# A transformer stack with a routed mixture of experts: the last block's tokens moved to partitions

### What does this kernel compute?

```
def rmsnorm_2(x, g):
    xf = x.astype(jnp.float32)
    y = xf * lax.rsqrt(jnp.mean(xf * xf, axis=-1, keepdims=True) + NORM_EPS)
    return (y * g.astype(jnp.float32)).astype(x.dtype)

# h = rmsnorm_2(x, ffn_norm); x = x + hierarchical_moe(h, ...); out = rmsnorm_2(x, final_norm)
def hierarchical_moe(h, w_rg, b_rg, w_re, b_re, w_g, w_u, w_d):
    hf = h.reshape(T, D)
    g_logits = (hf @ w_rg + b_rg).astype(jnp.float32)          # 4 groups
    g_sel = jnp.argmax(g_logits, axis=-1)
    p_group = ...                                              # softmax over groups, at g_sel
    e_logits = (jnp.einsum('td,gde->tge', hf, w_re) + b_re)    # 8 experts in each group
    e_in = ...                                                 # those of the chosen group
    top_vals, top_idx = lax.top_k(e_in, EXPERT_TOPK)           # 2
    weight = p_group * jax.nn.softmax(top_vals, axis=-1)
    ...
    # each token's row goes through its two experts:
    #   (jax.nn.silu(xb @ w_g[e]) * (xb @ w_u[e])) @ w_d[e]
    # and is added up with its weights
```

### What does the change do?

x is no longer normed in transposed form ahead of the router. TensorE turns x itself, pair of feature tiles by pair, right after the output units, and takes the router's logits from x with weights scaled by `ffn_norm`; each token's root mean square is then a number of its partition. The high and low parts of the turned rows (`htok_hi`, `htok_lo`) are scaled by it when they leave PSUM, x itself is kept in token form in `xT`'s memory (`xtok`), and `ffn_norm` is applied when the gathered rows leave PSUM. The scatter has tokens on partitions, its outputs leave PSUM in halves, and the final norm works by token with the weights `g_rows` on all partitions. The down weights of expert 0 are loaded ahead of its gate and up weights, and the down weights of the last expert are split into slot 0's tiles.

```
@@ tensor: after output units 28, 29
-            for u in (30, 31):
-                linear("blk2", u, "x_ready", b=2 + u % 2)
-            norm_sums()
-            own(7)
...
+            def turn_pair(pr):
+                pe.wait_ge(sem("x_ready"), 4 * norms[0] + pr + 1)
+                for k in (2 * pr, 2 * pr + 1):
+                    for t in range(2):
+                        b, o = (4 + t, k * P) if pr < 2 else (4 + pr, t * T + (k % 2) * P)
+                        mm = pe.transpose(ps[:, b, o:o + P], xT[:, k, t * P:(t + 1) * P], ident)
+                if pr:
+                    mm.then_inc(sem("x_turned"), 1)
+                for k in (2 * pr, 2 * pr + 1):
+                    for t in range(2):
+                        mm = pe.matmul(ps[:, 0, 64 * t:64 * t + NG + NE], xT[:, k, t * P:(t + 1) * P], wrout[:, k, :],
+                                       start=(k == 0 and t == 0), stop=(k == KT - 1), skip_group_check=True)
+                return mm
+            linear("blk2", 30, "x_ready", b=2)
+            turn_pair(0)
+            turn_pair(1)
+            linear("blk2", 31, "x_ready", b=3)
+            turn_pair(2)
+            turn_pair(3).then_inc(sem("logits_ready"), 1)
...
             wait("picked")
-            wait("htok_split", 2)
+            wait("htok_split", 4)
+            wait("x_kept", 4)
@@ scalar: the same stretch
-            norm((1, 2, 0))
             refill(1)
-            for j in range(2):
-                wait("h_turned")
+            refill(2)
+            act.activation(tok[:, 16:17], eps, ACT.Sqrt)
+            refill(0)
+            for piece in range(3):
+                wait("x_turned")
                 for t in range(2):
-                    copy(htok_hi[:, t, j * 512:(j + 1) * 512], ps[:, 2 * t + j, :]).then_inc(sem("htok_high"), 1)
+                    src = ps[:, 4 + t, :] if piece == 0 else ps[:, 5 + piece, t * T:(t + 1) * T]
+                    o, n = (512 * t, 512) if piece == 0 else (512 * (piece + 1) + T * t, T)
+                    ins = act.activation(waste[0][:, o:o + n], src, ACT.Square, accum_out=squares[:, t, piece:piece + 1])
+            ins.then_inc(sem("token_squares"), 1)
+            wait("token_totals")
+            act.activation(roots_, totals, ACT.Sqrt, bias=eps[:, 0:1], scale=1.0 / D).then_inc(sem("token_roots"), 1)
+            wait("token_rs")
+            for half in range(2):
+                for t in range(2):
+                    copy(by_block(token_half(htok_hi, t, half)), turned(t, half), rs[:, t:t + 1]).then_inc(sem("htok_high"), 1)
+            refill(1)
+            wait("logits_ready")
+            for half in range(2):
+                for t in range(2):
+                    if t == 0 or half == 0:
+                        wait("htok_split", 2 if half else 1)
+                    copy(by_block(token_half(xtok, t, half)), turned(t, half)).then_inc(sem("x_kept"), 1)
...
             for k in range(KT):
                 wait("gathered")
-                copy(hhi[:, k, :], ps[:, k, 0:T])
-                copy(mhi[:, k, :], ps[:, k, T:2 * T]).then_inc(sem("gathered_high"), 1)
+                copy(hhi[:, k, :], ps[:, k, 0:T], gdeal[:, k:k + 1])
+                copy(mhi[:, k, :], ps[:, k, T:2 * T], gdeal[:, k:k + 1]).then_inc(sem("gathered_high"), 1)
@@ vector: the same stretch
-            norm(col("ffn_norm", 0, KT), None, final=True)
-            refill(1)
...
+            token_rstd(3)
             wait("logits_ready")
-            dve.tensor_copy(adarow[0:NG + NE, :], ps[0:NG + NE, 7, 0:T]).then_inc(sem("logits_copied"), 1)
...
+            for t in range(2):
+                ins = stt(logit[:, t, :], ps[:, 0, 64 * t:64 * t + NG + NE], rs[:, t:t + 1], brout[:, :], ALU.mult, ALU.add)
+            link(ins)
...
-            htok_low(1)
+            wait("htok_high", 4)
+            for half in range(2):
+                for t in range(2):
+                    htok_low(t, half)
...
             for t in range(2):
                 for b in range(NG):
-                    dve.tensor_scalar(pick[:, t, b, :], c_("iota"), before[:, t:t + 1], ghot[:, t, b:b + 1],
-                                      ALU.is_equal, ALU.mult)
-                ins = dve.tensor_scalar(pick[:, t, NG, :], c_("iota"), beyond[:, t:t + 1], None, ALU.is_equal)
+                    ins = dve.tensor_scalar(pick[:, t, b, :], c_("iota"), before[:, t:t + 1], ghot[:, t, b:b + 1],
+                                            ALU.is_equal, ALU.mult)
             ins.then_inc(sem("picked"), 1)
+            for t in range(2):
+                dve.tensor_scalar(pick[:, t, NG, :], c_("iota"), beyond[:, t:t + 1], None, ALU.is_equal)
+            refill(1)
@@ sync: weights of expert 0
-                for s, w in enumerate((a["w_exp_gate_2"], a["w_exp_up_2"], a["w_exp_down_2"])):
+                weights = (a["w_exp_gate_2"], a["w_exp_up_2"], a["w_exp_down_2"])
+                for s in ((2, 0, 1) if isinstance(e, int) and e == 0 else range(3)):
@@ the last expert's down weights, and a group's output
+            def last_down_high(e, p):
...
+                act.wait_ge(used[0], e + (b_moe[0] + 1))
+                copy(whi[0][:, :], weights_of(2, p)).then_inc(high[2], 1)
+            def last_down_low(e, p):
+                dve.wait_ge(high[2], e + (b_moe[2] + 1))
+                dve.tensor_tensor(wlo[0][:, :], weights_of(2, p), whi[0][:, :].bitcast(F32), ALU.subtract).then_inc(split[2], 1)
...
             def output_high(g):
-                act.wait_ge(used[2], b_moe[2] + (g + 1) * EG)
...
-                copy(y_hi[:, :].rearrange("p (b n) -> p b n", b=2), ps[:, 6:8, :]).then_inc(sem("y_high"), 1)
+                for half in range(2):
+                    if half:
+                        act.wait_ge(used[2], b_moe[2] + (g + 1) * EG)
+                    else:
+                        act.wait_ge(sem("y_half"), g + 1)
+                    copy(y_hi[:, half * 512:(half + 1) * 512], ps[:, 6 + half, :]).then_inc(sem("y_high"), 1)
...
@@ tensor: scatter
-                    for f in range(2):
...
-                        pe.matmul(o, y_hi[:, c], pickT[:, g, :], start=True, stop=False)
-                        mm = pe.matmul(o, y_lo[:, c], pickT[:, g, :], start=False, stop=True)
+                    c = slice(half * 512, (half + 1) * 512)
+                    o, to = ps[:, 3 + q % 3, :], pickT[:, g, t * P:(t + 1) * P]
+                    pe.matmul(o, to, y_hi[:, c], start=True, stop=False)
+                    pe.matmul(o, to, y_lo[:, c], start=False, stop=True).then_inc(sem("scattered"), 1)
@@ the final norm
-            norm()
-            wait("out_turned")
+            for pr in range(4):
+                half, t = divmod(pr, 2)
+                act.wait_ge(sem("x_added"), 4 * (NG - 1) + pr + 1)
+                ins = act.activation(waste[1][:, 512 * pr:512 * (pr + 1)], token_half(xtok, t, half), ACT.Square,
+                                     accum_out=squares[:, t, half:half + 1])
...
             for t in range(2):
-                ins = copy(xout[:, t, :].rearrange("p (b n) -> p b n", b=2), ps[:, 2 * t:2 * t + 2, :]).then_inc(sem("out_ready"), 1)
+                piece = token_half(xout, t, 0)
+                copy(piece, piece, rs[:, t:t + 1]).then_inc(sem("out_early"), 1)
...
+            for t in range(2):
+                o, x, g = weighed_by_g(t, 0)
+                dve.tensor_tensor(o, x, g, ALU.mult).then_inc(sem("x_weighed"), 1)
+            token_rstd(2)
+            for t in range(2):
+                o, x, g = weighed_by_g(t, 1)
+                stt(o, x, rs[:, t:t + 1], g, ALU.mult, ALU.mult).then_inc(sem("out_late"), 1)
```

More of the change, by code:

```diff
@@ L203, in build @@
         wrout = sb("wrout", [P, KT, NG + NE])
-        brout = sb("brout", [1, NG + NE])
+        brout = sb("brout", [P, NG + NE])
+        gdeal = sb("gdeal", [P, KT])
+        tok = sb("tok", [P, 24])
         def c_(name, rows=slice(0, P)):
@@ L259, in build, with turned, token_half, by_block @@
         xout = xin
-        ps = ctx.enter_context(nc.psum_tensor("ps", [P, 8, 512], F32))
+        xtok = xT[:, :, :].rearrange("p k t -> p (k t)").rearrange("p (t n) -> p t n", t=2)
+        g_rows = nc.alloc_sbuf_tensor_at("g_rows", [P, D], F32, offset=offset_of["root"])
+        waste = hf[:, :, :].rearrange("p k t -> p (k t)"), ar(4096, 2048)
+        squares = tok[:, 0:6].rearrange("p (t n) -> p t n", t=2)
+        totals, roots_, rs = tok[:, 6:8], tok[:, 8:10], tok[:, 10:12]
+        ps = ctx.enter_context(nc.psum_tensor("ps", [P, 8, 512], F32))
+        def turned(t, half):
+            return ps[:, 4 + t, :].rearrange("p (b n) -> p b n", b=2) if half == 0 else ps[:, 6:8, t * T:(t + 1) * T]
+        def token_half(x, t, half):
+            return x[:, t, half * 512:(half + 1) * 512]
+        def by_block(x):
+            return x.rearrange("p (b n) -> p b n", b=2)
         overflow = sb("overflow", [P, 2], mybir.dt.int32)
@@ L461, in _ @@
```

(159 more changed lines are left out.)

### What does the profiler show before the change?

How to read it: one execution, slowest core, us unless ns; L and a number is a source line. 1 busy time by engine, 2 the same in 40 slices (tenths; PEclk the granted TensorE clock), 3 DMA queues, 4 the chain that set the end, 5 groups by cost and what they waited for, 6 DMA issues and landing times.

```text
span 1698.8 us, 29427 instructions
## 1 busy us (share of the span) xinstructions
PE 1607.3 (95%) x12411; PEld 1523.4 (90%) x12411; DVE 1131.3 (67%) x1156; ACT 779.2 (46%) x808; POOL 17.2 (1%) x24
## 2 busy tenths in 40 slices
PE   4999999789999999999999999999899889999995
PEld 2999998589999999999999999998688689999994
DVE  2776777567777777756655544664655568889983
ACT  2433345435333533334434334443454357777772
POOL 0000000300000000000000000000000000000000
PEclk8899999799999999999999999999999889999997
DMA  9897767336878587864536555364333519898980
GB/s 320 283 329 275 269 242 260 133 124 250 291 268 313 189 297 275 310 192 139 191 107 198 174 182 188 109 188 117 117 108 100 226 58 366 345 356 341 363 326 26
DMA packets 202482, 379.90 MB, mean 224 GB/s; under 512 B 12185, under 2 KB 157470, under 8 KB 190110
## 3 DMA queue, kind: packets, MB, share of 16 engines
q1 hardware_dynamic: 202398, 378.70, 63.2%
HBM read 377.63 MB, written 1.05 MB: 223 GB/s over the span
## 4 chain that ended last, share of the span: by engine, by line
PE 82%; DVE 8%; DMA 5%; ACT 4%; issue 2%; SPq 0%; ACTq 0%; DVEq 0%
PE ps L579 21%; PE ps L580 20%; PE ps L581 20%; PE ps L1197 2%; PE ps L1199 2%; PE ps L1198 2%; DVE wlo L1692 2%; PE ps L700 2%; ACT whi L1314 1%; DVE wlo L2227 1%; PE ps L1222 1%; PE ps L1223 1%; DMA ada_raw<-in_w_ada_dram 1%; PE ps L1224 1%; DMA raw<-in_w_exp_up_dram 1%
## 5 line engine op out<-in xcount | busy, mean ns | idle before, releaser
L1692 DVE TENSOR_TENSOR wlo<-raw,whi 128x2048 fp32r<-128x2048 f32 (+1 forms) x191 | 432.8, 2267 | 317.5 <-ACT whi L1314 317.3
L579 PE MATMUL ps<-hhi,whi 128*128 128x256 f32 (+1 forms) x2024 | 584.1, 289 | 5.1 <-DVE hlo L1702 3.9
L580 PE MATMUL ps<-hlo,whi 128*128 128x256 f32 (+1 forms) x2024 | 573.6, 283 | 0.0
L581 PE MATMUL ps<-hhi,wlo 128*128 128x256 f32 (+1 forms) x2024 | 573.6, 283 | 0.0
L1314 ACT ACTIVATE whi<-raw 128x2048 fp32r<-128x2048 f32 (+1 forms) x191 | 360.0, 1886 | 194.1 <-PE ps L581 153.5
L579 PEld LDWEIGHTS ps<-hhi,whi 128*128 128x128 f32 (+1 forms) x2024 | 388.9, 192 | 13.0 <-issue 10.2
L580 PEld LDWEIGHTS ps<-hlo,whi 128*128 128x128 f32 (+1 forms) x2024 | 389.1, 192 | 1.8 <-issue 1.4
L581 PEld LDWEIGHTS ps<-hhi,wlo 128*128 128x128 f32 (+1 forms) x2024 | 388.8, 192 | 0.0
L579 PE MATMUL ps<-hidhi,whi 128*128 128x256 f32 x704 | 201.1, 286 | 2.8 <-DVE wlo L1819 2.8
L581 PE MATMUL ps<-hidhi,wlo 128*128 128x256 f32 x704 | 199.2, 283 | 0.0
L580 PE MATMUL ps<-hidlo,whi 128*128 128x256 f32 x704 | 199.2, 283 | 0.0
(11 more groups left out here) (278 smaller groups left out, 2470.5 us busy)
## 6 DMA issues: line engine op xcount, KB each, us to landing
ada_raw<-in_w_ada_dram SPq DMA_DIRECT2D x72, 1024.0 KB, 5.3
raw<-in_ffn_wg_dram SPq DMA_DIRECT2D x44, 1024.0 KB, 6.1
raw<-in_ffn_wu_dram SPq DMA_DIRECT2D x44, 1024.0 KB, 5.4
raw<-in_ffn_wd_dram SPq DMA_DIRECT2D x44, 1024.0 KB, 6.7
raw<-in_w_in_dram SPq DMA_DIRECT2D x18, 1024.0 KB, 5.2
raw<-in_w_exp_gate_dram SPq DMA_DIRECT2D x16, 1024.0 KB, 6.5
raw<-in_w_exp_up_dram SPq DMA_DIRECT2D x16, 1024.0 KB, 8.6
raw<-in_w_exp_down_dram SPq DMA_DIRECT2D x16, 1024.0 KB, 4.9
```

Source lines behind the costliest of these rows:

```text
L579: pe.matmul(o, wh, xh, start=start, stop=False, skip_group_check=shared)
L580: pe.matmul(o, wh, xl, start=False, stop=False, skip_group_check=shared)
L581: return pe.matmul(o, wl, xh, start=False, stop=stop, skip_group_check=shared)
L1692: dve.tensor_tensor(wlo[s][:, 0:width], raw[s][:, 0:width], whi[s][:, 0:width].bitcast(F32), ALU.subtract).then_inc(split[s], 1)
```

### What were the times without the change?

| what | value |
| --- | --- |
| time, median of three runs | 1702.05 us |
| the profiled execution's own time | 1700.56 us |
| its span | 1698.8 us |
| TensorE (PE) matmul busy | 1607.3 us (95%) |
| VectorE (DVE) busy | 1131.3 us (67%) |
| ScalarE (ACT) busy | 779.2 us (46%) |
| TensorE's granted clock, 1322 to 1334 us (output units 30, 31) | 1.00 |
| the same, 1340 to 1346 us (norm) | 0.62 |
| the same, 1353.5 to 1361.4 us (router) | 0.60 |
| the same, 1371.3 to 1384 us (first expert) | 0.80 |
| the same, 1680 to 1699 us (final norm) | 0.75 |

### Did it help?

Faster: a run takes 1.8% less time than it did.

The changed kernel takes 1671.86 us (median of four runs, 1670.1 to 1674.31) against 1701.76 us for the kernel before beside it. The ratio is 0.9819, with a 95% interval of 0.9801 to 0.9837. The change saves about 30 us.

A forecast was written before the change was run, and what follows sets the result against it. Two serial stretches, last residual add to gather and last expert to store, lie alone on the path, with TensorE's expert work nearly unchanged between. Savings 8.5 + 4 + 3.5 + 11.5 = 27.5 us of 1702.05 give 1674.5 us, range 1666 to 1684.

The forecast's parts named there:

- Its three terms: Savings forecast ahead of the gather (8.5 us), at the last expert (4 and 3.5 us) and after the last add (11.5 us).
- Ahead of the experts: From the third block's last residual add to the gather and first experts: a shorter serial chain saves 8.5 us.
- the adds would hardly come earlier: Third block's last residual adds: two pairs of turns take back what loading the down weights earlier gives.
- The chain from the last add to the gather: Before the gather: new serial steps take about 12.5 us where 22.6 us stood, so 10 us go.
- The forecast's parts: Last add to gather: turns with logits 2 us, squares and root 2, copies and subtractions 5, ranking 1, picks 2.2.
- After the gather: VectorE splits the up weights (2.3 us) before reaching the gathered blocks, giving back about 1.5 us.
- The forecast's rival: First three or four experts: granted clock stays low, doubling their 8.7 us, ending near 1706 us; slower got 0.03.
- The last expert: End of the experts: early down-weight splits save 4 us, halved outputs and less TensorE idling 3.5 us.
- the whole of both splits: Last expert's down weights: splits of 1.92 us on ScalarE and 2.29 us on VectorE leave the path, saving 4 us.
- halves and a busier TensorE: Last expert: halved outputs overlap with the scatter and TensorE idles less, saving 3.5 us.
- The final norm: From the last add to the end of the span: 19.7 us become some 8.3 us, saving 11.5 us.
- Sums, root and reciprocal: Final norm after the square: these steps together were forecast at 1.5 us.

### Why was the prediction right, and which terms were mis-sized?

**The main cause.** The change takes serial steps off two stretches in which no expert can run: the stretch from the third block's output units to the first experts became about 13 us shorter, and the stretch from the last expert's hidden tile to the end of the kernel about 19 us. With only the front of the change (turned x, router and gather in token form, load order) the kernel took 1689.8 us against 1704.0; with the whole change it took 1671.9 against 1701.8, and 1672.7 against 1704.5 when it was timed again. The forecast was 1674.5 us, a saving of 27.5; the range of 1666 to 1684 held the time.

In the traces, taken from the first of the block's last four residual adds to the end, 378.9 us became 346.7, 32.2 us less, where the sum was 27.5. Its three terms were off by 4.8, 0.9 and -1.1 us; that the time came out 2.6 us from the forecast, and not nearer 5, is in part luck, as the medians fell by only about 30 us.

**Ahead of the experts: 8.5 us forecast, 13.3 traced.** The mechanism held, but this term was mis-sized, in three of its parts.
- The forecast said that the adds would hardly come earlier, as two pairs of turns ahead of the last output unit would take back what the earlier down load gives. The adds spanned 18.9 us before, 14.4 with the load order alone, and 17.0 with the change. The load order gave 4.5 us and the turns took back 2.6, so 1.9 us were left. The trace of before had shown VectorE idle for 9.01 us ahead of the split that stood in front of the last two adds, as the down load was third in the queue behind loads that wait for their slots. With the load order alone TensorE's end of unit 31 releases the last add, so that end bounds what the idle time can give back.
- The chain from the last add to the gather was forecast at 12.5 us and measured 11.4; before it was 22.6. The forecast's parts add up to 12.2 us, not 12.5. Measured, they are 1.7 us from the first turn to the squares (2 forecast), 1.6 for squares, root and reciprocal (2), 5.2 for copies and subtractions (5), 0.7 for the ranking (1) and 2.1 for the picks (2.2). The first was right by luck: a transpose took 0.11 us at the granted clock of 1.00, not the 0.22 taken from the transposes at the end of the kernel before, but two pairs of turns stand there and not one.
- After the gather 1.5 us were to be given back, since VectorE splits the up weights first. From the gather to the split of expert 1's gate weights it took 18.0 us instead of 16.1, so 1.9 were given back. But 2.0 us came back right behind it, from there to the next split: 6.9 us instead of 8.8. The forecast's sum had nothing for that part. TensorE's 30 small matmuls and transposes for slot weights and `pickT` took 2.40 + 1.16 us, at a granted clock of 1.00, instead of 3.28 + 2.24 us at 0.62; no run tested what let the clock rise earlier. Their lines in the chain of the kernel before, then the granted clock of the changed kernel (third number from the end of a line) in three stretches from the router to the first experts:

```profile
1377.70 3.28 PE ps L1265 x20
1380.98 2.24 PE ps L1270 x10
```

```profile
1346.00:1354.00 8.00, 2.29 (x10) 2.20 (x10) 6.79 (x25) 7.77 (x11) 0.00 (x0) 0.51 0.06 27
1354.00:1368.00 14.00, 13.56 (x53) 11.82 (x53) 13.18 (x46) 6.71 (x16) 0.00 (x0) 0.79 0.41 151
1368.00:1376.00 8.00, 7.18 (x60) 6.99 (x61) 4.12 (x11) 3.79 (x5) 0.00 (x0) 1.00 0.13 18
```

The forecast's rival was a clock that stays low through the first three or four experts. It did fall to 0.51 in the router, but it was at 1.00 from 1368 us on, within the first expert, and the experts' matmuls of 512 columns ran 0.23 us each.

**The last expert: 7.5 us forecast, 8.4 traced.** The forecast took the whole of both splits, 4 us, and 3.5 us for halves and a busier TensorE. From the end of expert 30's matmuls to the end of the last add there were 16.3 us before and 7.9 after. The wait itself gave 3.5 us, less than the two splits, because the hidden tile's own turn and copy (0.65 us) had been hidden behind them. The 12 down matmuls took 3.0 us instead of 5.0, at a clock of 1.00 instead of 0.56. The halved outputs and the scatter gave 2.8 us (3.7 against 6.4 us from the last of those matmuls to the end of the adds). So the mechanism held, and the size because two errors nearly cancel: the wait gave 3.5 us and not 4, clock and halves 4.8 and not 3.5. With this split alone undone in the changed kernel the time went from 1672.7 to 1677.0 us, 4.3 us where the traces of the two show 5.5.

After the wait of 4.8 us these matmuls started 0.43 us apart until the last three, after one of 1.3 us 0.23 us apart. The Trainium skill, "TensorE: Matmul & The Clock Gate", section "What's actually happening", says that throttling is the default state and that activity releases it, and section "Wait — 56ns, not 53.3ns?" gives 426.7 and 215.7 ns between starts of 512-column matmuls at 1.2 and 2.4 GHz. The traces agree at the lower clock; at the higher one the measured 0.23 us is a little more than the page's figure.

**The final norm: 11.5 us forecast, 10.4 traced.** From the start of the last add to the end of the span there were 19.7 us before; 8.3 were forecast and 9.3 measured. What was missing in the sum is a wait ahead of adding up the squares. VectorE weighs the first halves (1.29 us, from 1664.63 us) ahead of adding up the squares, and ScalarE's last square was done at 1664.7 us, so the sums came 1.1 us after they could have. Sums, root and reciprocal themselves took 0.7 us, where 1.5 were forecast; the last add and the squares behind it took 1.5 us instead of 1.2. The steps that went were the right ones: 5.4 us of sums over partitions, a reciprocal of 128 x 256 (1.76 us, against 0.17 for the 128 x 2 that replaced it) and 3.5 us of transposes.

**What stays open.** The lengths say 32.2 us and the medians 30 to 32. No run separates the final norm from the scatter by halves: 10.4 and 2.8 us are read from traces, and with both put back, and the front and the last expert's split kept, the kernel took 1687.9 us, its trace from the block's first of those adds to the end 13.4 us more than the changed kernel's. In the profiled runs of the changed kernel the code ahead of the change, which is the same but for three small loads and one scaling, took 5.9 and 6.3 us longer than in the single profile of before, and 0.4 to 3.8 us longer in the kernels with parts of the change. With the longest of these goes a granted clock of 0.91 instead of 0.97 between 1200 and 1300 us: both profiles of the changed kernel show it, and one of the changed kernel without the last split (3.8 us longer), but not a second one of that same kernel (0.97, and 2.8 us longer). No run was made to tell chance from cause.

### What carries over to other kernels?

When a stretch is a chain of small steps over all engines, count the steps and pick the layout in which the reduction runs along the free dimension: a per-token factor on partitions can be applied in the copies that leave PSUM anyway. A wait ahead of TensorE can cost more than its length: here the matmuls behind a wait of 4.8 us ran at a granted clock of 0.56, those behind one of 1.3 us at 1.00. So the split of the last weights belongs into any buffer that has come free. Before crediting an earlier load, find what bounds the waiting instruction next: of 9 us of idle time on VectorE only 4.5 came back, and 2.6 of them were spent on work placed ahead of the last add.

### What did the runs show of the hardware?

A per-partition scale makes a ScalarE copy from PSUM longer: 128 x 256 took 0.38 us without and 0.47 us with `gdeal` as scale. The Trainium skill, "ScalarE: Activation LUTs", section "What ACT_TABLE_LOAD costs", puts about 93 ns on each such operand, and the trace agrees (0.09 us). On VectorE the subtraction of that shape took 0.41 us, and 0.48 us with the scale. The 16 subtractions behind the gather now start 0.39 us apart. Most of them started 0.33 us apart before, but the last six stood in pairs behind waits for ScalarE's copies, so from first to last the 16 took between 6.3 and 6.4 us both times. At 0.33 us apart they would take about 1 us less in the changed kernel, an estimate from 16 times 0.06 us.
